# A down product of a feed-forward layer by seven block products in place of eight, with the inner tiles combined at gate and up

## What was changed

Outputs, hidden tiles and down weights are taken as 2 x 2 blocks: even and odd hidden tiles (11 of each), even and odd output tiles (4 of each), and the two halves of positions. Seven block products, in `ORDER`, each go over four rows of outputs; one row of one product is a unit of 11 tiles, 28 units in all. A block product is done with all its four rows before the next begins, and each unit is added to the outputs it belongs to. The combined hidden tiles (`T_1`, `T_2`, `T_4`, and the combined B12) are made and stored during gate and up. The tiles come back through a ring of 16 places; the raw tile stands where its low part is then written. The down weights come in quarters of 11 tiles (1408 elements a partition), and four sums of them are made in place.

```diff
+        ORDER = [6, 0, 3, 4, 1, 2, 5]
+        ROWS_ = KT // 2
+        UNITS = len(ORDER) * ROWS_
+        RING = 16
+        LATE_TILE = DT - 1
...
+        B11, B22, B12, B21, T_1, T_2, T_4 = range(7)
...
+        SOURCE = {6: A22, 0: A11, 3: A22, 4: A21, 1: A22, 2: A12, 5: A12}
+        down_sets = weights.over_sets
...
+            if before < 2 * ROWS_:
+                eng.wait_ge(by_act, before + 1)
+            if before >= ROWS_:
+                eng.wait_ge(by_dve, before + 1 - ROWS_)
...
+                def down_lo(e):
+                    pool.wait_ge(down_hi_done, e + 1)
+                    pool.tensor_tensor(down_sets[e % 2][1][:], quarter(SOURCE[ORDER[e // ROWS_]], e % ROWS_),
+                                       down_sets[e % 2][0][:].bitcast(F32), ALU.subtract).then_inc(down_lo_done, 1)
...
+                def down_hi(e):
+                    wait_source(act, e)
+                    if e < 2:
+                        act.wait_ge(set_lo_done, PRODUCTS * MATS)
+                        act.wait_ge(tile_out, 16 * stores_before(GROUPS - 1))
                     else:
...
+                        act.wait_ge(unit_done, e - 1)
+                    act.copy(down_sets[e % 2][0][:], quarter(SOURCE[ORDER[e // ROWS_]], e % ROWS_)
+                             ).then_inc(down_hi_done, 1)
...
+                def make_tile(group, k):
+                    b11, b22, b12, b21, t1, t2, t4 = (tile_of(group, name) for name in range(7))
+                    out, a, b = ((t1, b12, b11), (t2, b22, t1), (b12, b22, b12), (t4, b21, t2))[k]
...
+                    dve.tensor_tensor(out, a, b, ALU.subtract).then_inc(tile_made, 1)
...
+                def sum_one(r):
+                    wait_quarter(dve, A21, r)
+                    dve.wait_ge(down_lo_done, r + 1)
+                    dve.tensor_tensor(quarter(A22, r), quarter(A22, r), quarter(A21, r), ALU.add).then_inc(s1_made, 1)
+                def sum_three(r):
+                    dve.wait_ge(s1_made, r + 1)
+                    wait_quarter(dve, A11, r)
+                    dve.tensor_tensor(quarter(A21, r), quarter(A11, r), quarter(A21, r), ALU.subtract
+                                      ).then_inc(s3_made, 1)
+                def sum_two(r):
+                    dve.wait_ge(down_lo_done, 2 * ROWS_ + r + 1)
+                    dve.wait_ge(s3_made, r + 1)
+                    dve.tensor_tensor(quarter(A22, r), quarter(A22, r), quarter(A11, r), ALU.subtract
+                                      ).then_inc(s2_made, 1)
+                def sum_four(r):
+                    dve.wait_ge(down_lo_done, 5 * ROWS_ + r + 1)
+                    dve.wait_ge(s2_made, r + 1)
+                    dve.tensor_tensor(quarter(A12, r), quarter(A12, r), quarter(A22, r), ALU.subtract
+                                      ).then_inc(s4_made, 1)
...
+                def take_unit(e):
+                    i, r = divmod(e, ROWS_)
+                    dve.wait_ge(unit_done, e + 1)
+                    dve.wait_ge(by_act, ROWS_ + r + 1)
+                    if e > ROWS_:
+                        dve.wait_ge(by_dve, e - ROWS_)
+                    got = unit_bank(e)
+                    c11, c12, c21, c22 = y[0][:, 2 * r, :], y[1][:, 2 * r, :], y[0][:, 2 * r + 1, :], y[1][:, 2 * r + 1, :]
+                    sums = {1: ((c21, c21),), 2: ((c12, c11),), 3: ((c22, c12), (c21, c21)),
+                            4: ((c21, c21), (c22, c22), (c12, c12)), 5: ((c11, c11),), 6: ((c12, c12),)}[i]
+                    for out, a in sums:
+                        last = dve.tensor_tensor(out, a, got[:], ALU.add)
+                    last.then_inc(by_dve, 1)
...
                 end = MATS - 1
                 dve.wait_ge(p1_copied, MATS)
                 take(end, 1, u2[:], p1, 0).then_inc(taken, 1)
-                group_lo(0)
                 take(end, 2, gate_block[0], p1, 0).then_inc(taken, 1)
-                group_lo(1)
+                tile_lo(0)
+                tile_lo(1)
                 take(end, 3, v_sum[:], u2, 1).then_inc(taken, 1)
                 pair_silu_of(end, 0)
-                group_lo(2)
-                weight_lo_down(DOWN)
+                for g in range(2, 5):
+                    tile_lo(g)
                 take(end, 4, u3[:], u2, 1)
                 take(end, 4, gate_block[1], v_sum, 3).then_inc(taken, 1)
-                weight_lo_down(DOWN + 1)
+                tile_lo(5)
                 pair_silu_of(end, 1)
-                group_lo(3)
                 take(end, 5, gate_block[0], v_sum, 3).then_inc(taken, 1)
+                tile_lo(6)
+                tile_lo(7)
+                pair_silu_of(end, 2)
+                for k in range(2):
+                    make_tile(GROUPS - 1, k)
                 take(end, 6, gate_block[1], u3, 4).then_inc(taken, 1)
-                group_lo(4)
-                hidden_lo(0, LAST_PAIR)
-                weight_lo_down(DOWN + 2)
+                tile_lo(8)
+                tile_lo(9)
                 pair_silu_of(end, 3)
-                hidden_lo(0, LAST_PAIR + 1)
-                pair_silu_of(end, 2)
-                clear_sum(0)
-                for m in range(KT - 1):
-                    add_result(m)
-                    if m in (3, 4):
-                        for f in range(3 * (m - 3), min(3 * (m - 2), AHEAD)):
-                            hidden_lo(1, f)
-                for f in range(AHEAD, FT):
-                    hidden_lo(1, f)
-                add_result(KT - 1)
-                clear_sum(1)
-                add_result(KT)
-                dve.wait_ge(rs_done, 2)
-                dve.wait_ge(h2_in[0], 32)
-                for m in range(KT):
-                    finish(m)
-                    if m == 3:
-                        add_result(KT + 1)
-                for m in range(2, KT - 1):
-                    add_result(KT + m)
+                make_tile(GROUPS - 1, 2)
+                make_tile(GROUPS - 1, 3)
+                tile_lo(LATE_TILE)
+                for e in range(UNITS):
+                    i, r = divmod(e, ROWS_)
+                    if e == 1:
+                        clear_sums()
+                    if e > ROWS_:
+                        take_unit(e - 1)
+                    if r == 0 and i:
+                        for g in range(DT * i + 9, DT * (i + 1)):
+                            tile_lo(g)
+                    if i == 1 and r < 3:
+                        sum_one(r)
+                        sum_three(r)
+                    elif e == 2 * ROWS_ + 1:
+                        sum_one(3)
+                        sum_three(3)
+                    if i == 2:
+                        sum_two(r)
+                    elif i == 5:
+                        sum_four(r)
+                    if i + 1 < len(ORDER):
+                        for n_ in {0: range(0, 2), 1: range(2, 4), 3: range(4, 9)}.get(r, ()):
+                            tile_lo(DT * (i + 1) + n_)
+                    if 4 * ROWS_ < e <= 5 * ROWS_:
+                        for q in range(2):
+                            add_result(2 * (e - 1 - 4 * ROWS_) + q)
+                    elif e > 5 * ROWS_:
+                        add_result(e - 1 - 3 * ROWS_)
+                    if e in (UNITS - 3, UNITS - 2):
+                        if e == UNITS - 3:
+                            dve.wait_ge(rs_done, 2)
+                            dve.wait_ge(h2_in[0], 16)
+                        for m in range(MP_):
+                            finish((e == UNITS - 2) * MP_ + m)
+                take_unit(UNITS - 1)
...
-                def down(s, m):
-                    e = s * KT + m
-                    if e >= 2:
-                        pe.wait_ge(y_squared, e - 1)
-                    elif m == 0:
-                        pe.wait_ge(taken, 6 * (MATS - 1))
-                    else:
-                        pe.wait_ge(p1_copied, MATS)
-                    for part in range(3):
-                        b = DOWN + 3 * e + part
-                        pe.wait_ge(w_lo_done, b)
-                        fs = range(part * KT, min((part + 1) * KT, FT))
-                        for f in fs:
-                            if m == 0:
-                                pe.wait_ge(hid_lo, FT * s + f + 1)
-                            last = three(pe, y_bank[m % 2][:], w_hi[b % 2][:, f - fs.start, :],
-                                         w_lo[b % 2][:, f - fs.start, :], hidden("hi", s, f), hidden("lo", s, f), f == 0,
-                                         f == FT - 1)
-                            if e == KT - 1 and f not in LAST_OF_BLOCK:
-                                last.then_inc(hid_free, 1)
-                        last.then_inc(w_used, 1)
+                def down(e):
+                    i, r = divmod(e, ROWS_)
+                    pe.wait_ge(down_lo_done, e + 1)
+                    wait_bank(pe, e)
+                    hi, lo = down_sets[e % 2]
+                    for n_ in range(DT):
+                        g = DT * i + n_
```

(221 more changed lines are left out.)

266 lines of the change are left out of this document (119 added, 147 removed).

## What the kernel has to compute

```python
D_FF = -(-8 * D_MODEL // (3 * 256)) * 256
...
        h = h + rms_norm(mixed @ w_o[l], g_mix_post[l])
        hn = rms_norm(h, g_ffn_pre[l])
        ff = (jax.nn.silu(hn @ w_gate[l]) * (hn @ w_up[l])) @ w_down[l]
        h = h + rms_norm(ff, g_ffn_post[l])
    return h[:, N_META:]
```

## Baseline

| What | Value |
|---|---|
| Median of 3 runs | 2090.6 us |
| Span of the profiled execution | 2089.3 us |
| TensorE matmuls (PE) busy | 2042.2 us, 98%, 12440 matmuls |
| VectorE (DVE) busy | 1290.4 us, 62% |
| ScalarE (ACT) busy | 959.2 us, 46% |
| GpSimd (POOL) busy | 440.1 us, 21% |
| DMA | 182.18 MB, mean 87 GB/s |
| Granted TensorE clock | 9 tenths or more in all 40 slices |

### Profiler output for the unedited kernel

How to read it: one execution, slowest core, us unless ns; L and a number is a source line. 1 busy time by engine, 2 the same in 40 slices (tenths; PEclk the granted TensorE clock), 3 DMA queues, 4 the chain that set the end, 5 groups by cost and what they waited for, 6 DMA issues and landing times. The chain is left out here.

```text
span 2089.3 us, 32718 instructions
## 1 busy us (share of the span) xinstructions
PE 2042.2 (98%) x12440; PEld 1730.1 (83%) x12440; DVE 1290.4 (62%) x1951; ACT 959.2 (46%) x1574; POOL 440.1 (21%) x273
## 2 busy tenths in 40 slices
PE   8999999999999999989999998999999999999999
PEld 8998888888888888778888887877888888888886
DVE  3402765856757658458888888387766676642522
ACT  7314454544654555555555555455323232433422
POOL 1110000000000000122222221120445445334443
PEclk9999999999999999999999999999999999999999
DMA  5111111121121220321111111544212222444452
GB/s 190 64 59 61 47 56 62 50 70 59 41 70 45 65 64 31 111 97 43 47 42 45 42 45 35 186 171 176 95 72 91 81 76 86 161 171 141 152 191 91
DMA packets 79648, 182.18 MB, mean 87 GB/s; under 512 B 7137, under 2 KB 28065, under 8 KB 77889
## 3 DMA queue, kind: packets, MB, share of 16 engines
q1 hardware_dynamic: 79552, 180.89, 24.9%
HBM read 142.45 MB, written 38.40 MB: 87 GB/s over the span
## 5 line engine op out<-in xcount | busy, mean ns | idle before, releaser
L88 PE MATMUL h_bank<-hn_hi,w_hi 128*128 128x512 f32 (+2 forms) x952 | 363.0, 381 | 2.8 <-ACT raw L724 1.6
L90 PE MATMUL h_bank<-hn_hi,w_lo 128*128 128x512 f32 (+2 forms) x952 | 353.0, 371 | 0.0
L89 PE MATMUL h_bank<-hn_lo,w_hi 128*128 128x512 f32 (+2 forms) x952 | 352.6, 370 | 0.0
L88 PEld LDWEIGHTS h_bank<-hn_hi,w_hi 128*128 128x128 f32 x952 | 179.0, 188 | 29.5 <-issue 4.8
L90 PEld LDWEIGHTS h_bank<-hn_hi,w_lo 128*128 128x128 f32 x952 | 178.7, 188 | 27.8
L89 PEld LDWEIGHTS h_bank<-hn_lo,w_hi 128*128 128x128 f32 x952 | 179.1, 188 | 23.5
L724 ACT COPY raw<-h_bank 128x512 f32<-128x512 f32 (+2 forms) x119 | 63.9, 543 | 260.2 <-PE h_bank L90 229.8
L2336 ACT CAST w_hi<-w_raw 128x1024 fp32r<-128x1024 f32 x78 | 81.8, 1050 | 212.7 <-PE f_bank L90 201.6
L1151 POOL MEMSET ckv_hi<- 128x224 f32 x1 | 0.3, 285 | 730.4 <-POOLq L591 730.4
L2306 POOL TENSOR_TENSOR w_lo<-w_raw,w_hi 128x1024 fp32r<-128x1024 f32 x45 | 108.8, 2419 | 145.0 <-ACT w_hi L2336 145.0
L903 DVE TENSOR_TENSOR w_lo<-w_raw,w_hi 128x1024 fp32r<-128x1024 f32 x52 | 63.5, 1221 | 113.2 <-ACT w_hi L704 113.2
(11 more groups left out here) (449 smaller groups left out, 5320.7 us busy)
## 6 DMA issues: line engine op xcount, KB each, us to landing
w_raw<-in_w_ffn SPq DMA_DIRECT2D x82, 512.0 KB, 3.4
w_raw<-in_w_hgrn SPq DMA_DIRECT2D x54, 512.0 KB, 3.3
raw_up<-in_w_ffn SPq DMA_DIRECT2D x18, 512.0 KB, 4.5
hidden<-gate_blocks SPq DMA_DIRECT2D x34, 256.0 KB, 2.0
w_raw<-in_w_out SPq DMA_DIRECT2D x14, 512.0 KB, 4.0
X<-in_x SPq DMA_DIRECT2D x8, 520.0 KB, 9.3
values<-values_h SPq DMA_DIRECT2D x32, 128.0 KB, 1.7
values_h<-values SPq DMA_DIRECT2D x8, 512.0 KB, 4.6
```

The source lines that it names most:

```text
L88: pe.matmul(out, wh, xh, start=start, stop=False)
L89: pe.matmul(out, wh, xl, start=False, stop=False)
L90: return pe.matmul(out, wl, xh, start=False, stop=stop)
```

## A guess before measuring

TensorE was taken to set the time in both stages. From 2090.6 us, 29.9 us of removed matmuls came off and 8 us of waits and extra work came back, giving 2069 us, range 2059 to 2086.

## Measured

Run time stayed within half a per cent, up by 0.17%.

In 20 runs of each on the same chips the kernel before took 2090.98 us in the median and the changed one 2094.98 us (2092.66 to 2099.77). The ratio is 1.0017, 95% interval 1.0011 to 1.0023: slower by 0.17%, which is within 0.2%, and 26 us above the 2069 us that was predicted. The profiled execution is one of the longer ones (its span is 2096.3 us, and that execution took 2098.13 us), so its stretches sum to some 3 us more than the median.

What follows compares the result with a forecast made beforehand.

Steps and rivals of the forecast that it cites:

- 132 matmuls go and each is worth 0.227 us, 29.9 us in all: Down product on TensorE: 1056 matmuls become 924, all those removed on the path, 29.9 us less.
- the added subtractions fit into the gate and up stage: Gate and up pairs: four added VectorE tile subtractions, 2.8 to 6.7 us, fit in the free 12.8 us per pair.
- the eleventh tile of the first unit costs about 4 us: Down stage start: VectorE needs some 10 to 11 us, TensorE arrives after 6.8 us, a wait of about 4 us.
- the last unit's extra step costs about 1 us: End of the down stage: the last unit must be added to its output before squaring, about 1 us.
- the queue and ScalarE's order cost about 3 us in all: Second block product: seven weight loads ahead of its tiles in one DMA queue, ScalarE waiting in order, about 3 us.
- VectorE's two prices: VectorE: tile subtractions at 691 or 1664 ns; 1408-element sums at 1.9 us quick or 4.6 us slow.
- The prediction's way to the other side: Block products: slow sums need 38 us of VectorE in 30 us; some 35 us of waits, 2095 us; slower 0.08.

## Review

### Why the prediction was wrong

The time came out at 2094.98 us, outside the range of 2059 to 2086 us, and it did not fall.

**The main cause.** Hidden tiles that are brought back from DRAM just in time for each block product land late, and everything behind them on in-order programs stops TensorE. With the refills left out, and all splitting into high and low parts kept, the kernel takes 2067.4 us against 2093.3 us for the kernel before on the same chip (ratio 0.9881). The changed kernel stands at a ratio of 1.0017, so that the refills cost (1.0017 - 0.9881) x 2093.3 = 28.5 us, give or take 4. Of this, 17.4 us come from the order of transfers in the one queue alone: with a 2 MB residual load, one weight quarter whose load waits for a sum, and one more weight quarter moved behind the tiles, and nothing left out, the kernel takes 2079.5 us (ratio 0.9934).

**That 132 matmuls go and each is worth 0.227 us, 29.9 us in all: right.** The profile counts 12308 matmuls in place of 12440, at the same step of 0.227 us wherever TensorE does not wait. With the refills and most of GpSimd's subtractions left out the down stage lasts 218.0 us in place of 242.8 us, 24.8 us less. The 5.1 us that are missing are 5.2 us of waits in the first unit and their slow matmuls, less what the kernel before has of both. That whole kernel took 27.1 us less than the kernel before.

**That the added subtractions fit into the gate and up stage: right.** TensorE is busy for 60.00 of 60 us there in the changed kernel.

**That the eleventh tile of the first unit costs about 4 us: too low.** Two waits, 2.3 us on the ninth tile and 2.8 us on the eleventh, make 5.1 us, and the eight slow steps behind the second add 1.7 us.

**That the last unit's extra step costs about 1 us: about right.** From the last down matmul to the end of the span it is 15.2 us, before 14.7 us. A wait of 3.1 us for VectorE's sum of squares, four units before the end, was in no term.

**That the queue and ScalarE's order cost about 3 us in all: the step that failed.** The prediction looked at one place, the start of the second block product, and there the trace has no wait of TensorE. The waits for tiles and for what queued behind them came in other places: 4.2 us at the third unit (a pair of tiles behind three weight quarters, 7.0 us from issue to landing), 5.1 us at 1928 us (tiles behind a weight quarter whose load waits for a sum), 3.8 us in the fifth block product (tiles behind 2 MB, 13.0 us to landing), and four of 0.3 to 1.2 us on the tenth tiles of later block products. These are 16.7 us in place of 3, and the slow matmuls behind them come on top. A ring of 16 places holds only five tiles more than one product: the refills come in a burst at the last of its four rows, and what stands ahead of them in the queue at that moment counts in full.

**The clock was not in the sum.** Steps longer than the normal 0.227 us, right behind the waits, add 10.6 us; in the kernel before they add 0.9 us. Behind each of the waits of 2.8 us and more stood 7 to 12 such steps, most of 0.42 or 0.43 us, and the granted clock reads 0.50 from 1987 to 1992 us, around the end of the 3.8 us wait, which is 1.2 of 2.4 GHz. Behind the waits of 0.3 to 1.2 us stood one step of 0.34 us each. So each long wait was paid a second time in part.

**VectorE's two prices were taken as a quick and a slow price without saying when each holds.** The 1664 ns and the 691 ns in the kernel before are the same kind of operation, both inputs in SBUF, without and with GpSimd at work. In the timeline of the kernel before:

```profile
1524.06 0.69 DVE L2665 TENSOR_TENSOR gate_blocks<-gate_blocks 128x512 f32<-128x512 f32 x1 [0.70 <-ACT gate_blocks L2414]
1524.62 1.29 POOL L2311 TENSOR_TENSOR set_lo<-combos,set_hi 128x512 fp32r<-128x512 f32 x1 [3.00 <-ACT set_hi L2399]
1524.79 1.67 DVE L2667 TENSOR_TENSOR gate_blocks<-gate_blocks,up_blocks 128x512 f32<-128x512 f32 x1
```

The slow one ends 0.55 us behind GpSimd's subtraction. The same holds in the changed kernel. While GpSimd runs its subtraction of 1408 elements, 3.2 us, a VectorE operation with both inputs in SBUF only gets going behind it: 2.69 us in place of 0.68, and one of 1.6 us that began beside GpSimd's took 4.70 us. The Trainium skill, page "SBUF — State Buffer", section "Who interferes with whom", says that a VectorE instruction with two SBUF inputs contends with a GpSimd instruction that reads SBUF, and that the second to issue blocks fully; this trace agrees, also in that the operation with one input in PSUM keeps its 0.69 us. The prediction's way to the other side, all sums at the slow price of 4.6 us, did not come, although its time, 2095 us, is the one that was measured: the 16 sums took 34.9 us, 2.2 us each, and VectorE was busy for 157 of 215 us in the down stage (1835 to 2050 us), not for more than all of it. That the number agrees is luck; what came of that way is that ScalarE and the transfers queued behind one another, in some of the block products. This effect is a second cause of the loss, and only together with the late tiles: with GpSimd doing one eleventh of its subtractions the kernel takes 2080.7 us (ratio 0.9935), 17 us less than the changed kernel by the ratios; with the refills out already, the same cut brings 2067.4 to 2066.3 us, which is no difference. The two shares overlap and do not add up.

**What stays open.** With the queue in better order some 11 us remain against the kernel without refills: waits of 0.3 to 1.2 us in the first units of the later block products, 2.4 us at the third unit, and 3.1 us ahead of the matmul that takes VectorE's first sum of squares. That last wait was 1.1 us without refills, 0.6 us with GpSimd's subtractions cut to one eleventh, and gone with both left out, so it is not the queue's order alone. How the rest divides between the length of the transfers (about 5 us for a pair of tiles), the transfers' load on anything else and VectorE being held up was not tried, nor were the better order and less work for GpSimd tried together.

### What to carry to other kernels

A product with fewer matmuls but more traffic pays only if its refills have slack. Take the moment at which a place comes free and the moment at which its tile is needed, and put between them the whole contents of the queue at that moment, the wait of the entry ahead, and the rounding in two engines; a mean rate hides this. In one in-order queue, a load that waits for an engine's result, or a large load that nobody needs soon, goes behind the burst of small urgent ones. And a wait of TensorE of a few microseconds is priced with the slow matmuls behind it: here 24.8 us of waits came with 10.6 us in longer steps.

### What the runs showed of the hardware

- Taking work from GpSimd and giving it to VectorE made VectorE less busy: 145.76 us in place of 157.12 us from 1835 to 2050 us, with 26 subtractions of 1408 elements more in that stretch. The low parts of the hidden tiles, 1.36 and 1.12 us in the mean before, took their own 0.69 us again.
- GpSimd itself took from 3.2 to 4.57 us for one and the same subtraction of 1408 elements. One of 4.54 us began at 1923.74 us, 0.1 us behind a VectorE sum of 1.62 us, so the two hold each other up in both directions.
- TensorE's steps after a wait: after the wait of 5.1 us eight matmuls followed at 0.42 to 0.46 us, and after that of 3.8 us, from 1988.35 to 1993.21 us, eleven matmuls started where 21 would fit at 0.227 us.
- From 1850 to 1860 us, with weight loads and tile loads in the queue together, the transfers ran at 417 GB/s (DMA share 1.02), while the mean of the kernel was 90 GB/s. A mean rate said nothing about the wait at that point.
